# Placement of weight casts and S5 table steps in a two-layer recurrent decoder on 8 cores

## The edit

`AHEAD_IN` names two dense stages, of blocks 1 and 2 in layer 0. Before, all eight casts of `AHEAD1` stood in the dense stage of block 1, one behind every fourth `f1` step of each half. Now four stand in each of the two stages: in each half one behind `f1` step 7 and one behind `f2` step 3. All eight quads of the tables now stand in phase 1 (before: two in phase 0, six in phase 1), and the table steps of phase 1 are woven in between 0.15 and 0.98 of its weight instead of 0.05 and 0.95. The `ORDER` strings, which give each engine the order of its lanes, are those of the new schedule (left out below).

```diff
@@ -24,6 +24,7 @@
 I2P = 1.0 / (2 * PI)
 HEADS = {"m": 0, "r": 4, "h": 8}
 RING = {"D": 3, "M": 3}
+AHEAD_IN = ((1, 0), (2, 0))
 STAGED = ("ca", "cb", "X1", "X2", "T")
 AHEAD0 = (('f2', 0, 5), ('f2', 0, 7), ('pg', 0, 0), ('pg', 0, 1))
 AHEAD1 = (('f1', 1, 1), ('f1', 1, 3), ('f2', 1, 1), ('f2', 1, 3), ('f1', 1, 5), ('f1', 1, 7), ('f2', 1, 5), ('f2', 1, 7))
...
@@ -266,10 +267,12 @@
     for hf in range(2):
         for j in range(16):
             out += [(("f1", b, L, hf, j), 2.1 * f, (("f1", L, hf * 4 + j // 4),))]
-            k = 4 * hf + j // 4
-            if (b, L) == (1, 0) and j % 4 == 3 and k < len(AHEAD1):
-                out += [(("pc", AHEAD1[k], "f1", b, L, hf, j), 0.0, ())]
-        out += [(("f2", b, L, hf, c), 4.2 * f, (("f2", L, hf * 4 + c // 2),)) for c in range(8)]
+            if (b, L) in AHEAD_IN and j == 7:
+                out += [(("pc", AHEAD1[4 * AHEAD_IN.index((b, L)) + 2 * hf], "f1", b, L, hf, j), 0.0, ())]
+        for c in range(8):
+            out += [(("f2", b, L, hf, c), 4.2 * f, (("f2", L, hf * 4 + c // 2),))]
+            if (b, L) in AHEAD_IN and c == 3:
+                out += [(("pc", AHEAD1[4 * AHEAD_IN.index((b, L)) + 2 * hf + 1], "f2", b, L, hf, c), 0.0, ())]
     out += [(("pl", b, L, c), 2.7 * f, (("pg", L, c // 4), ("pp", L))) for c in range(8)]
     out += [(("pl2", b, L), 0.5, (("pp", L),))]
     if L == 1:
@@ -281,8 +284,8 @@
 
 def tables(part):
     if part == 0:
-        return [(("qp", i), 3.0, ()) for i in range(7)] + [(("q0",), 12.0, ())] + [(("qr", q), 6.0, ()) for q in range(4)] + quads(0, 2)
-    return quads(2, 8) + [(("q1",), 0.0, ()), (("hx", 1), 0.0, ())]
+        return [(("qp", i), 3.0, ()) for i in range(7)] + [(("q0",), 12.0, ())] + [(("qr", q), 6.0, ()) for q in range(4)]
+    return quads(0, 8) + [(("q1",), 0.0, ()), (("hx", 1), 0.0, ())]
 
 
 def quads(lo, hi):
@@ -326,7 +329,7 @@
             b, L = FLOW[ph]
             m = mixer_a(b) if L == 0 else mixer_c(b)
         q = tables(ph) if ph < 2 else []
-        flat += woven([(d, 0.0, 1.0), (m, 0.0, 0.93), (q, 0.3 if ph == 0 else 0.05, 0.95)])
+        flat += woven([(d, 0.0, 1.0), (m, 0.0, 0.93), (q, 0.3 if ph == 0 else 0.15, 0.98)])
     begun, last, seq = {}, {}, {"D": [], "M": []}
     current = {}
     for pos, (lane, step, used) in enumerate(flat):
```

More of the change, by code:

```diff
@@ L69 @@
     "pe":
[L70 to L77, removed]
@@ L78 @@
-    "act":
[L79 to L85, removed]
@@ L86 @@
-    "dve":
[L87 to L98, removed]
@@ new lines @@
+        "12k11c2H213e33b97f129M2D4MDMD2M3D2M3DM18DMDM9DM3DMDM2D9M19Q23D16M5QM3QD7MD5MD7MD10M8Q2D6MD2MDM2D3M8QDM2DMDM2D4MDMD2MD8M5QM3QMD6MD3MDM6D3MD3M8D2M3D3M3D"
+        "2M2D8Q4D10M3D2M3D2M5Q2M2D3Q5D4M6DM12D5M10QDM2D2M2DM11D11MD6M2D6MD3M2DM4D4M2D2M2DM16D6M2D2M2D2M2D2M2DMDM5DM2DM5DM6D4MDMD3MD7MD8M2D5M5D9MD2MD2MD2M5D3MD3"
+        "MDM9D4M10DMDM3DM2D3MDM11D7M11D4M8DM11D6M7D4M18DM4DM13D2M3D16M4D10M18D6M2D7M4D12M10D2M2D2M2D2M2DM18D2M2DMDM5D2MDM6D4M3D2M6DM9D3MDM5D7M6DM2D2M8DM2DM31D6"
+        "M2D4M4DM5DM16D8MD7MD6MD7MD7MD2M2D5M7D10M4D4M2D2M2D2M16D2M5D2M3D2M3DM6D3M3DM2DM14D3M2DM13D5MD2M2DMD7M4D4M2DM2D6M6D6M2D7M3D6M2DM27D6MD2MDMDMDM2DM2DMDM3D"
@@ new lines @@
+        "2M3DMD2M3DMDM8DM3D3MD7MD8MD2MD8M2D5M6D6M2D3MD2MD2MD2M5D7M2D4M2DM8DM6DM2D3MDM6D7M6D4M13DM17D6M8D4M8DM6DMD2M3D6M3DM2D2MD4M3D3M2DM3D2M3DM4D5M9D3MD2M5D6MD"
+        "2MD2M2D3MD2MD2M10D2M8DM3D4MDM3D4MDM3DMD2M2DM6D11MD4M19D8M3D2M6D9M2DM7D8M2DM3DM10D3MD5MDM11D7M27D5M11DMD2MD3MD11MD2M5D8MDM3D9M20D8MDM2D7MDM5D7M2D3MD2MD"
+        "2MD2M4D7M2D4M2DM6DM10DM6D4M12D7M17D4M10DM23D6M6D4M18DM11D3M6D7M23D6MD4M2D3MD5MD2M4D2MD6M6D3M3D2M23D6M5D3MDM30D2M2DM2DM2DMDM9DM2D2M7DM3D3M11D2M3DM5D6MD"
+        "MD4M4D7M4DMD3M18DM5D6M3D4M4D2M4D2MD6MD7M2D5MDM18D4MD5M6D9M6D4M5D3MD2M15D7M2DM10D7M191D",
@@ new lines @@
+    "act":
+        "12k11c213e2H97f33b3MQ2MQ4M2Q31M3Q4MQ6M2Q6MQ2M2Q4MQ19M2Q3MQ10MQ7MQMQ13M2Q2M2DMDMQMDMDMDM2Q2DMDMDM2DQ5DMD2Q4D3M2DQD3M2DM2QD6M2Q3M5Q3M3DM3D2QD9M4Q5MQ2M2Q"
+        "8M2QM2QMQ7M2Q10DM4DM5Q6D2Q3D11MDM2D3M2QD3M2QDQ4MD3M2DM2QD7MD2MD2QM2QDMQM2Q9MD2MD2MQ2MDQ2M3QD3MDM2Q7D3M2D3M2DQ4M6Q3M2D3M2D3M2DM4D4M2D10MDMD2M2DM2DMDMDM"
+        "6D6M2DM4DM10D30M9DM5D10MD2M2D2MDMDM7D7M2D4MD4M3D3M2D5MD7M5D4M7D2M15D2M5D2M16D3M4D14M6D29M23D2M3D2M3DM3D2MD2MD2MDMD3MD6MDM2D9M2D2M3DM12D4M6D2M20D2M6D2M"
+        "4D28M9D2M2DMDMDM7D10MD2M2DM3D2M3D2M2D2MD2M2D3MDMD3MD3MD4MD3MD3M2D3M4DM5D4M6DM3D4M3DMD4MDMDMD5M2D2M2DMDM2DMDM5D6M2DM5DM15D35M10DMDMDM5D8M2D2MD2M2D2M2D2"
+        "M8D20MD3MD4M5D4MD2M23D2M2D2M2D3M4D5MD2MD3MD2MD2MD3M3DM3D2M5DMDMDM4D6M2D2MD4MDMDMD2M2D2MD13M10DMD3M2D3M3D3M3D3M3DM4D4M2DMD4M2DMD4MD5M3DM2D4MDMD3M2DM9D3"
+        "M15D7MD2M7D12M4D6M3D4M5D5M3DM4D9M11D3M3D8M2D2MD2MD2M3D2M8D12M3D8M2D6MDM13D4M6D2M18D2M7D2M8D3M9D7M6D14M15DMD2M4DM4D2M8D2MDMD4MD2MD4M9DM2DM2DM2DM2DM2DM2"
+        "DM5DMD2M2D2MD3M3D3MD4M2D2M2DM3D5MD4M2D3M12D4MD2M11D2M6D2M6D3M2D5MD5M3D3MDMD4MD5M2DM2D4MDM2D3M3DM6D2MDM3D6M117D",
@@ new lines @@
+    "dve":
+        "6Q11c12k2H213e97f33b16Q11M7Q17MQ39MQ2M9QMQ2MQ2M5Q6M2Q3MQ2M3Q7MQ3MQ2M5Q5M2QM4Q14M7Q12M2Q5MQ21MQ2M2QM7Q4M2Q6M2Q10MQM4Q10M2Q8M2Q2M5Q5D3Q2DQDQ3D3Q2DQD2Q2D"
+        "Q4D14MQ2DQDQ2DQDQ3M2DM2QMQMQMQMQMQM2D2MQMQM2QMQM2D4M2D2M6QMQ2M2D2M3QMQMQ17M2Q2M2D3M2D2M2DM2DMD2M2DMD15M3QM2D6MD5M2DM3D6M3D5MD14M3Q7M2DMD2M2DMD2M2D4M2D"
+        "9M3Q4M2D4M2DM2D5M2D7M3Q9M2D7M2D9M2DM4D2M4D3MD3MD3Q2M16D3Q15M4D3M2D2M2D2MDMDM2DMD2MDM2D2MDMD2M2D2MD12MDM5Q2M2DMD2MDM2D2MDMD2M2DMDMDMDMD2M3DMDM2DMDM2DM3"
+        "D2MD9M2DMD11M2DMD5M5D2MD10M2D9M2D5M2D3M2D5M2D5M2D4M2D4M2D3M2D4MDM3D2M2D2M4D9M2D2MD6M6D7M2DMD2M6D13M6D6M2D3M2D4M2D2MDM5DM4D3M2D2MDMD3M2DM8D2MDMDM2DMD2M"
+        "D4M4DMD2M26D2MD2M4DM3D2M7D3M2DM3DM7D4M12D20M2D2M2D9M5D2MD2M5D4MD7M2DM3D2M7D16M16D9M16D6M4D3M2DMD3M3DMD3M5D4M4D4M5DMD3M3DMD2M3DMDM3DMDM3D2M6DM13DMD5M18"
+        "D4M2D7M2DM4D3M8D6M3D8M2D4MD5M3D6M3D7M2D4M4D7M2D3M6D16M12D11M8D3M2D2MD2MD5M2DMDMD4M2DMDMD2M2D2MDMD7M2DMDMD8M2D2M2D2MDMDM2D2MDMDM2DMDMDM3DMDM3D3MDM3D3M3"
+        "D3MD3MDMDMD12MD4M3D3MD5M5D3MD4M2D2MDM2DMDM2DMDM6D8M2D9M4D5M2D4M2D4M2D3M2D3M2D5M2D2M3D2M4D9M2D2MD6M3D3M2D2MD6M6D8M2D2M8D13M6D13M2D5M4DM2D5M2DMD5MDM6D2M"
+        "DMDM2DMD2M5D5M2D2M20D2M2DMDMDM2D2M4D2MDMDMDM5D2M3DM7D6M3D6M3D2M2D4MD3M2D2MD6M2D5M2D2M2D3M4D9M2D7M10D11M9D28M2D2MD3M2D2MDM2D18MDM2D9M2D8M2D8M2D8M2D5M2D"
+        "3M2D16M2D2M6D4M4D2MD2MD7M3D4M3D2MD2M9D7M2D6MDMD8M2D3M3DMDM2DMDMD2M3DMDM3DMDM4DM2D7MDMDM2DMDMDM27D28M2DM4D11M2D5M2D15M2D8M12D7M3D5MD3M2D6M3D5M3D5M6D2M6"
+        "D13M6D9M2D9M4DM4D2M2DMD3M3DMD3MD2M14DMDMD2M2DM2D2M4D2MDMDM3DM4D2M16D2M4DMDM2DM3D2M7D3M2DM3DM6D3M10D10M12D2MD2M2D4MD3M5D2M4D5M2DMD3M2D2M2D2M2D4M4D2M2D3"
+        "M2D2M2DM6D2M10D9M2DMD2MD4M57D9M12D6M2D11M2D2M2D11M2DM2D7M2D5M2DM2D7M2DMD2M17D8MDM2D2M3D9M4D3M4D6M2D13M2D15M2D2M2D2M4D4MD2MD7M3D5M3DMDMDM3D7M3D2M4D2M4D"
+        "2MDMD7M2D5M3DMD2M2D2M6D6M165D",
@@ L99 @@
     "sp":
[L100 to L103, removed]
+        "11M12k2cbc2b2c8fb138Mb6fb13Q2b3Qb2fQb3Q2f4Q2b5Qb4fb5Q2b2fb5Q2f10Mb21e5Q4f4eb5Q2eb5Q3e2f2e7Q2f5H7e4f8e2f2ec8ec2ec4e9f72M4e12f6e15f10e20M4ec2e2c4M2e6f2e"
@@ L104 @@
+        "3f6e3f10ef37M2e4M4e2fb6e2f2bf4e2b4e6f20M4e39Mb2f4e2fb4eb2fb8eb2f2b2fb12e4f269D2e5H4e2f4e2f6e4f12ef81M2e2f6e3f4e2f2e2f20M2f71D2e38M4f8e2f8e4M2f4e2f4e18"
+        "M4f6e3M2e3M2e2M2e3M8e2f2e2f25M4f4e2M2e3M2eM2e2M4e3M6ef19M2e4M2ef2ef6e3f4e137D4e6f20M6e36M10e4f12e2f14e5Mf4M2e2f8e3f8e4f21M2f2e16M6e3M2e2M2eM2e10M6e137"
+        "D36e71D",
     "pool":
-        "3f3eD687M11c2H33b9Q4f2e3k2ek2e30Q4e8Q2e5Q2eQ2e3Q2e7Q2e3Q2e4Q2eQ2e6Q2e6Q2e6Q3e11Q4e10Q66D4k19f4k66D73f46e66D146e466D",
+        "2fef2eD11c687M2H33b9Q4f2e3k2ek2e11Q8e7Q2e2Q2e5Q2e7Q2e6Q2e4Q2e4Q2e9Q2e14Q3e15Q4e17Q66Dk17fk2f2k66D73f4k46e66D146e466D",
```

## The program it belongs to

```python
def trunk(x, p, pos, ab_state, cd_state, prm):
    ...
    for i in range(DEPTH):                       # DEPTH = 2
        j = i // 2
        hn = rmsnorm(h, prm['norm_mix'][i])
        if i % 2 == 0:
            out, *st = ab_mixer(hn, ...)         # mLSTM and retention, 4 heads each
        else:
            out, *st = cd_mixer(hn, ...)         # HGRN2, 4 heads, and S5: 32 groups, 64 complex states
        h = h + out
        hn = rmsnorm(h, prm['norm_ff'][i])
        h = h + jnp.matmul(jnp.square(jax.nn.relu(jnp.matmul(hn, prm['w_ff1'][i]))), prm['w_ff2'][i])
        gate = jax.nn.sigmoid(jnp.matmul(rmsnorm(h, prm['norm_ple'][i]), prm['w_ple_gate'][i]))
        h = h + gate * jnp.matmul(p[i], prm['w_ple_proj'][i])
    y = rmsnorm(h, prm['norm_final'])
```

## Where the time went without the edit

| | |
|---|---|
| time, median of 3 runs | 2332.87 us (2281.23 to 2338.25) |
| profiled execution | 2285.76 us, span of its slowest core 2284.2 us |
| spans of the 8 cores | 2262.4 to 2284.2 us |
| TensorE matmul busy | 1929.6 us, 84% |
| VectorE busy | 1469.7 us, 64% |
| ScalarE busy | 999.3 us, 44% |
| GpSimd busy | 189.9 us, 8% |
| moved by DMA | 446.35 MB, mean 195 GB/s |
| chain that ended last | TensorE 57%, VectorE 15%, DMA 11%, issue 9%, ScalarE 4% |

### Profiler output for the unedited kernel

The page is one execution under the profiler, slowest core; times in us unless marked ns, Lnnn a source line. Parts: engine busy times, 40 slices in busy tenths (PEclk is TensorE's granted clock), DMA queues, the critical chain, the costliest instruction groups (busy, mean ns, idle before and its releaser), DMA issues.

```text
span 2284.2 us, 38490 instructions; the slowest of 8 cores (2262.4 to 2284.2 us)
## 1 busy us (share of the span) xinstructions
PE 1929.6 (84%) x11356; PEld 1019.5 (45%) x11356; DVE 1469.7 (64%) x3139; ACT 999.3 (44%) x1878; POOL 189.9 (8%) x214
## 2 busy tenths in 40 slices
PE   2662698977985989978999999899898979899887
PEld 0331343433442445434444454345355547554465
DVE  4886978568742665563579656747976664645854
ACT  2424463434514434534536444464344445454344
POOL 3002444441000000000000000000000000000000
PEclk9665699989987999989999999999999989999999
DMA  9786178845789578489856445765668568567575
GB/s 199 201 115 180 64 176 197 233 116 169 162 197 189 162 198 268 156 218 241 248 163 204 168 150 172 224 213 178 225 214 296 176 224 270 178 218 239 185 243 188
DMA packets 127124, 446.35 MB, mean 195 GB/s; under 512 B 50384, under 2 KB 67920, under 8 KB 80464
## 3 DMA queue, kind: packets, MB, share of 16 engines
q1 hardware_dynamic: 115104, 381.00, 49.6%
q0 software_dynamic: 11824, 62.90, 17.6%
HBM read 425.49 MB, written 90.70 MB: 226 GB/s over the span
## 4 chain that ended last, share of the span: by engine, by line
PE 57%; DVE 15%; DMA 11%; issue 9%; ACT 4%; SPq 2%; DVEq 0%; ACTq 0%; POOL 0%; POOLq 0%
PE pd L581 22%; PE pd L845 15%; PE pm L581 7%; PE pm L648 6%; DMA wD<-wb 4%; DVE FR L1466 3%; DMA wM<-wb 2%; PE pn L593 1%; DMA wD<-wf 1%; DVE hnM L1661 1%; SPq L2479 1%; DVE FR L1754 1%; DMA wb<-uaT 1%; SPq L2508 1%; DVE tD L1466 1%
## 5 line engine op out<-in xcount | busy, mean ns | idle before, releaser
L581 PE MATMUL pd<-hnD,wD 128*128 128x512 bf16 (+2 forms) x3040 | 604.2, 352 | 37.6 <-DMA wD<-wb 21.7
L845 PE MATMUL pd<-hid,wD 128*128 128x512 bf16 (+2 forms) x2560 | 501.9, 351 | 27.4 <-DMA wD<-wb 18.1
L581 PEld LDWEIGHTS pd<-hnD,wD 128*128 128x128 bf16 x3040 | 294.2, 99 | 307.1 <-issue 70.1
L845 PEld LDWEIGHTS pd<-hid,wD 128*128 128x128 bf16 x2560 | 249.1, 98 | 251.9 <-issue 43.5
L1296 ACT ACTIVATE rr<-pd 128x512 bf16<-128x512 f32 (+2 forms) x320 | 167.7, 530 | 222.0 <-PE pd L581 192.9
L1278 ACT ACTIVATE sqD<-h 128x512 bf16<-128x512 f32 (+2 forms) x200 | 113.0, 565 | 309.4 <-DVE h L1466 221.4
L1466 DVE TENSOR_TENSOR tD<-pd,rsD 128x512 f32<-128x512 f32 (+2 forms) x240 | 145.3, 607 | 153.1 <-PE pd L845 122.8
L581 PE MATMUL pm<-hnM,wM 128*128 128x512 bf16 (+2 forms) x1056 | 219.5, 363 | 18.0 <-DVE ektm L1739 9.4
L1466 DVE TENSOR_TENSOR hid<-rr 128x512 bf16<-128x512 bf16 (+2 forms) x160 | 72.8, 455 | 207.7 <-ACT rr L1296 207.3
L648 PE MATMUL pm<-wM,hnM 128*128 128x512 bf16 x784 | 189.8, 392 | 6.9 <-DVE g L1864 1.7
L581 PEld LDWEIGHTS pm<-hnM,wM 128*128 128x128 bf16 x1056 | 105.7, 101 | 124.1 <-issue 45.1
(11 more groups left out here) (345 smaller groups left out, 2574.0 us busy)
## 6 DMA issues: line engine op xcount, KB each, us to landing
wD<-wb SPq DMA_DIRECT2D x172, 1024.0 KB, 6.4
wM<-wb SPq DMA_DIRECT2D x82, 1024.0 KB, 7.8
wD<-wf POOLq DMA_DIRECT2D x31, 1024.0 KB, 11.2
wb<-wD SPq DMA_DIRECT2D x31, 1024.0 KB, 10.2
wb<-wf POOLq DMA_DIRECT2D x12, 1024.0 KB, 18.2
wM<-wf POOLq DMA_DIRECT2D x10, 1024.0 KB, 18.4
wb<-wM SPq DMA_DIRECT2D x10, 1024.0 KB, 21.1
yT<-h SPq DMA_DIRECT2D x12, 512.0 KB, 8.9
```

The lines of the kernel that those rows point to most:

```text
L581: mm = pe.matmul(ps[0:m, 0:n], w[:, k, o:o + m], src[:, k, so:so + n], start=(k == 0), stop=(k == nk - 1))
L845: mm = pe.matmul(ps[:, 0:n], w[:, k, :], hid[:, k, 0:n], start=(k == 0), stop=(k == 15))
```

## Timing with the edit

Faster: a run takes 1.4% less time than it did.

The kernel with the change took 2252.65 us (median of 4 runs, 2249.2 to 2269.32); the kernel before, with one more run of it, 2281.23 to 2338.25 us. The ratio is 0.986, 95% interval 0.9817 to 0.9904: faster by 1.4%, which on the profiled 2285.76 us is 32 us. The prediction was 2259 us in a range of 2225 to 2303. (The ratio leaves out runs in which one half of the chip ran at a lower clock, and the median of before, 2332.87 us, is such a run.)

A forecast was written before the change was run, and what follows sets the result against it. The prediction took TensorE to bound the kernel after its opening. From 2285.8 us it took off 10 us for the moved quads and 17 us for the spaced casts, giving 2259 us, range 2225 to 2303.

The forecast's parts named there:

- within 2%: The whole kernel's time changes by no more than 2% either way; chance 0.74, against 0.20 for faster and 0.06 for slower.
- TensorE bounds the kernel, so a stall removed comes off the end almost in full: After the opening TensorE is busy 84% of the 2284.2 us span, about 93% from 900 to 1300 us.
- the first place: 180 to 280 us, where the first mixer ends: TensorE idle 60 us of 100; net 10 us gained.
- Main cause, first part: 180 to 280 us: two early table quads stall TensorE 12.2 us and slow VectorE by 10 us; moving them returns 18.
- The 10 us of slowed convolution steps: 180 to 280 us: VectorE convolution steps take 1138 ns beside GpSimd's tables against 741; 24 steps make 10 us.
- Gain and price of the first part: 180 to 280 us gives back 18 us; two quads cost the first dense stage 5 us plus 3 interference; net 10.
- Interference: First dense stage: the two moved quads slow VectorE there, costing some 3 us.
- Main cause, second part: the clumped casts: Casts from 594.58 and 689.84 us delay weight loads; spacing returns 25 us, four moved casts cost 8, net 17.
- The way to the other side: Late h[1] load delays the second dense stage, moved casts stall the third: 15 us each against 10 gained; slower 0.06.

## Afterwards

### Why the prediction was right, and where its steps were not

The changed kernel took 2252.65 us against a forecast of 2259; the forecast gain was 27 us and the measured one 32 us (ratio 0.986, 0.9817 to 0.9904). The range held and "within 2%" was right. The gain came from two things: a new order of the lanes, which let the first dense stage start at 197.4 instead of 277.9 us and end 25.2 us earlier, and weight casts set apart, which made the second dense stage 27.9 us shorter; the third stage gave 18.6 us of it back. Of the prediction's steps, one named the wrong reason, several sizes were off and one term was missing.

- *TensorE bounds the kernel, so a stall removed comes off the end almost in full.* Right for the second dense stage: TensorE was busy 27.0 us more between 580 and 760 us, and the stage was 27.9 us shorter. For the first place it was too hopeful: 33.1 us more busy time between 180 and 280 us became 25.2 us by the end of the first dense stage. Of the 39.6 us that the mean core won, all were won by the end of the fourth dense stage; behind it the kernels run alike (1051.7 and 1054.1 us).
- *Main cause, first part: the order in which TensorE met its work.* Between 180 and 280 us TensorE was busy 39.76 us of 100 before, at a granted clock of 0.60, and 72.87 us after, at 0.83. The prediction had the place and the sign right. Its reason was a wait of 12.2 us for the ScalarE output of the table quads, and 10 us of VectorE slowed by GpSimd. But TensorE's six largest groups of waits there add up to 59.3 us, and only that one is a quad's; the other five, 47.1 us, are waits for the mixer's own results (13.1 us for `g`, 9.4 for `ektm`, 8.8 for `hnM` and 5.0 for `ss` from VectorE, 10.8 for `sqM` from ScalarE). With all quads taken out of the old order TensorE was still busy only 53.0 us of that stretch (41.9 with them, same core), and with all quads taken out of the new order 87.1 us. What left it idle was the order. The first dense matmul stood behind the next block's mixer projections and two quads, and came at 277.9 us, though the cast of `mix` that it needs was done by about 204 us; GpSimd cast the stage's next weights only at 290.36 us, so DMA was busy 0.22 of its time between 200 and 280 us. After the change the front came at 197.4 us, the casts at 211.66 us, and the DMA share there was 0.76.
- *The 10 us of slowed convolution steps moved instead of going away.* The 24 steps that took 1138 ns each beside GpSimd before take 1111 ns each after: they moved into the first dense stage, where all the quads now run. Over the whole span the convolution steps took 88.9 us before and 83.4 us after. (The prediction compared 1138 ns with a mean of 741 ns that mixes three widths; steps of the same width take 748 ns with the quads left out, so the difference was read rightly.)
- *It takes both moves.* With only the front of the first dense stage moved ahead and the quads left early, the stage ended 10.8 us later than before (567.0 us). With the quads behind it and the rest of the new order, as in the change, it ended 36.0 us earlier than that (531.0 us). The sum is the 25.2 us won by then. How the 36.0 us divide between the place of the quads and the rest of the order was not tried.
- *Gain and price of the first part.* Forecast: 18 us back, 8 us paid, net 10. Measured with the new order and late quads, and all eight casts put back as they were: the stage began 80 us earlier and was 55 us longer, and its end came 24.7 us earlier; at the end of the kernel 14 us were left (ratio 0.9939). So both terms were far too small and their difference came near by luck. The price missed that the mixer work which used to run ahead of the stage, and the two quads, now run inside it.
- *Interference.* 3 us was put down for VectorE slowed by the two moved quads. In three groups of VectorE with the same count in all kernels (the last section has their rows) the first dense stage shows 25.4 us without quads, 41.1 us with six quads before and 48.9 us with eight after: 7.8 us more in these groups alone.
- *Main cause, second part: the clumped casts.* Right in kind. With the casts spread over two stages and nothing else changed, stage 2 was 24.6 us shorter (forecast 25), and 27.9 us in the whole. Stage 3 paid 10.9 us for its four casts (forecast 8). That alone made the kernel 0.4% faster (ratio 0.9959, 0.992 to 0.9998), about 9 us, where 17 were forecast; the stages of its profiled execution give 15 us. With all eight casts kept in stage 2 but spaced evenly, the kernel was as fast as with the whole change (ratio 0.9844, 0.9787 to 0.9901): the spacing is what counts.
- *A term that was missing.* The new order costs stage 3 10.0 us with no cast moved into it, and wins 5.6 us back in stage 4. The forecast had neither.
- *The way to the other side: a late load of `h[1]` and a stalled third stage, 15 us each, 2305 us.* (Its terms add up to 2306.) The load was issued at 531.65 us and landed 11.1 us later, and engines waited 2.6 us for it. It came 4.9 us ahead of the end of the stage; in the kernel before it already came 5.7 us ahead (554.16 us), so the change made nothing late there. The third stage did pay 18.6 us, more than that rival asked, and more than the forecast's 8.

Net: by the ratios of the two halves run alone, the first part was forecast 4 us too small (10 against 14) and the second 8 us too large (17 against 9). That the sum came within 7 us of the measured time is in part luck: the halves alone add up to 23 us and the whole to 32, and the intervals overlap, so whether the halves help each other is open.

### What to carry to other kernels

Where an engine is idle beside a busy neighbour, ask first what its fixed order has put ahead of work that is already ready. Add up all of its waits in the hole before blaming one of them. Leave the suspected work out altogether: if the hole stays, it is the order. Moving one of two queued groups may only move the hole, so try both and each alone. Transfers that nobody needs soon cost less when they are spaced by the progress of the stage than when they are issued in a row (here 237.1 against 255.2 us for the stage), and it mattered less in which stage they stood.

### What the runs showed of the hardware

VectorE slows beside GpSimd by kind of operand, and by more than was expected. Core 0, first dense stage, groups by form (each shape of operand apart), changed kernel with quads (busy us, then the mean ns of one):

```profile
L1757 DVE SCALAR_TENSOR_TENSOR FR<-FR,cwh 128x512 f32<-128x512 f32 x24 | 26.7, 1111 | 1.1
L1469 DVE TENSOR_TENSOR h<-h,tD 128x512 f32<-128x512 f32 x16 | 18.9, 1180 | 0.5
L1469 DVE TENSOR_TENSOR tD<-pd,rsD 128x512 f32<-128x512 f32 x24 | 16.3, 679 | 14.9 <-PE pd L848 10.2 <-PE pd L584 4.7
L1469 DVE TENSOR_TENSOR hid<-rr 128x512 bf16<-128x512 bf16 x16 | 16.0, 999 | 5.1 <-ACT rr L1299 5.1
L2198 DVE TENSOR_SCALAR hnD<-h,pvec_ 128x512 bf16<-128x512 f32 x16 | 14.0, 875 | 1.1
```

The same stage of the changed kernel without quads:

```profile
L1771 DVE SCALAR_TENSOR_TENSOR FR<-FR,cwh 128x512 f32<-128x512 f32 x24 | 17.9, 748 | 1.2
L1483 DVE TENSOR_TENSOR tD<-pd,rsD 128x512 f32<-128x512 f32 x24 | 16.4, 682 | 24.6 <-PE pd L848 19.6 <-PE pd L584 4.0 <-remote 1.0
...
L1483 DVE TENSOR_TENSOR h<-h,tD 128x512 f32<-128x512 f32 x16 | 11.0, 685 | 0.5
L2212 DVE TENSOR_SCALAR hnD<-h,pvec_ 128x512 bf16<-128x512 f32 x16 | 7.7, 484 | 1.1
L1483 DVE TENSOR_TENSOR hid<-rr 128x512 bf16<-128x512 bf16 x16 | 6.7, 417 | 7.6 <-ACT rr L1306 7.4
```

And three of these groups in the kernel before, which has six of the eight quads in this stage:

```profile
L1466 DVE TENSOR_TENSOR hid<-rr 128x512 bf16<-128x512 bf16 x16 | 18.5, 1157 | 13.3 <-ACT rr L1296 13.3
...
L1466 DVE TENSOR_TENSOR h<-h,tD 128x512 f32<-128x512 f32 x16 | 12.2, 764 | 0.6
...
L2195 DVE TENSOR_SCALAR hnD<-h,pvec_ 128x512 bf16<-128x512 f32 x16 | 10.4, 650 | 0.5
```

With the quads in, operations that read SBUF alone go from 748 to 1111, 685 to 1180, 484 to 875 and 417 to 999 ns: 8.8 + 7.9 + 6.3 + 9.3 = 32.3 us. The one whose first input is the PSUM bank `pd` stays at 682 and 679 ns. The time line of the same core ties this to GpSimd: of the 16 steps `h<-h,tD`, the 10 that run at the same time as a GpSimd tensor_tensor take 1.48 us in the mean and the other 6 take 0.68 us; of the 16 steps `hid<-rr`, 9 take 1.46 us and the other 7 take 0.41 us; `tD<-pd,rsD` takes 0.68 us either way. The Trainium skill, "SBUF — State Buffer", section "Who interferes with whom", says that a VectorE instruction with two SBUF inputs contends with a GpSimd instruction that reads SBUF, and one with at most one SBUF input outside the two-port modes does not. The trace agrees for both kinds: the convolution steps, `h<-h,tD` and `hid<-rr` (a square, both inputs `rr`) have two SBUF inputs and slow down, `tD<-pd,rsD` has one and does not. The group `hnD<-h,pvec_` has one large SBUF input and slows all the same, from 484 to 875 ns; whether it runs in such a mode no run here shows.

With the eight quads left out of the changed kernel its first dense stage ends 65 us earlier, though GpSimd is busy only 9% of the kernel's time. The quads need all engines in turn: in the changed kernel's first dense stage ScalarE waited 14.1 us for their stores (`wb<-uaT`) to land, and TensorE 11.5 us for ScalarE's part of them. How the 65 us divide between such waits and the 32 us of slower VectorE work was not measured apart.
